# Product-key stage: which engine copies the later gate groups out of PSUM, and the order of the first loads

## The diff under test

The first table block is issued ahead of the iota and the scores, and the second between the scores and the residual store. Groups planned up to one block after the last selection piece, rounded up to whole batches of four groups, are copied by ScalarE as before; the others are copied by VectorE, after its low parts of the next block. The plan puts the last selection piece in block 35, which gives `by_act` = 44: groups 44 to 95 (52 of the 96) go to VectorE. Its copies have a semaphore of their own, and those who wait for copied groups wait for both counts.

```diff
--- before.py
+++ after.py
@@ -2574,6 +2574,9 @@
     last_piece = SEL_PIECES - 1
     n_rows = 2 * PEER_SLOTS
     rows_chosen = at[("sel", 0, last_piece)]
+    per_batch = G_BATCH // G_TOK
+    selected_by = at[("sel", NT - 1, last_piece)]
+    by_act = per_batch * -(-sum(1 for b in group_at if b <= selected_by + 1) // per_batch)
     with Stage(nc, "peer") as st:
         raw = st.sb("raw", [P, PR_RAW, 2 * D])
         high = st.sb("high", [P, 2, 2 * D], F32R)
@@ -2610,10 +2613,20 @@
             [st.sem(f"{x}{s}") for s in range(2)] for x in ("gelu_stored", "staged_out", "g_in", "a_in"))
         product_done, c_high_done, c_low_done, tile_summed, added, stored = (
             st.sem(x) for x in ("product_done", "c_high_done", "c_low_done", "tile_summed", "added", "stored"))
-        idx_done, row_used, dots_gelu, coef_done, h_out, h_back, gated, minus_done, distance = (
+        idx_done, row_used, dots_gelu, coef_done, h_out, h_back, gated, minus_done, distance, group_taken_dve = (
             st.sem(x) for x in ("idx_done", "row_used", "dots_gelu", "coef_done", "h_out", "h_back", "gated", "minus_done",
-                                "distance"))
+                                "distance", "group_taken_dve"))
         row_in = [st.sem(f"row_in{s}") for s in range(ROW_RING)]
+
+        def groups_taken(engine, count):
+
+            engine.wait_ge(group_taken, min(count, by_act))
+            if count > by_act:
+                engine.wait_ge(group_taken_dve, count - by_act)
+
+        def staged_part(n):
+            batch, part = divmod(n, per_batch)
+            return staged[:, batch % 2, :, part * G_TOK:(part + 1) * G_TOK]
 
         def used(engine, q):
 
@@ -2626,17 +2639,21 @@
 
             @block.sync
             def _(sp):
+                def load_down(q):
+                    sp.dma_start(raw[:, q % PR_RAW, :], io["peer_down_t"][q].rearrange("p j k c -> p (j k c)")
+                                 ).then_inc(raw_in[q % PR_RAW], 16)
+
+                load_down(0)
                 sp.dma_start(select.iota[:, :], io["c_iota128"].partition_broadcast(P)).then_inc(select.iota_in, 16)
                 sp.dma_start(sc[:, :], score_dram[SEL_TILES[0]]).then_inc(select.sc_in, 16)
+                load_down(1)
                 sp.dma_start(h_dram.rearrange("t p d -> p t d"), h[:, 0:DENSE, :]).then_inc(h_out, 16)
                 for q in range(PEER_BLOCKS + 6):
-                    if q < PEER_BLOCKS:
+                    if 2 <= q < PEER_BLOCKS:
                         if q >= PR_RAW:
                             sp.wait_ge(low_done, 2 * (q - PR_RAW + 1))
                         if q < PAIRS:
-                            sp.dma_start(raw[:, q % PR_RAW, :],
-                                         io["peer_down_t"][q].rearrange("p j k c -> p (j k c)")
-                                         ).then_inc(raw_in[q % PR_RAW], 16)
+                            load_down(q)
                         else:
                             b = q - PAIRS
                             sp.dma_start(raw[:, q % PR_RAW, :].rearrange("p (j d) -> p j d", j=2),
@@ -2654,7 +2671,7 @@
                     for n in range(G_BATCHES):
                         per = G_BATCH // G_TOK
                         if group_at[n * per + per - 1] + 4 == q:
-                            sp.wait_ge(group_taken, (n + 1) * per)
+                            groups_taken(sp, (n + 1) * per)
                             sp.dma_start(g_dram[:, :, n, :].rearrange("g p c -> p g c"),
                                          staged[:, n % 2, :, :].rearrange("p (g k) t -> p g (k t)", g=G_LOADS)
                                          ).then_inc(staged_out[n % 2], 16)
@@ -2738,7 +2755,7 @@
                     pe.wait_ge(onehot_done, n + 1)
                     pe.wait_ge(gated, G_TOK * (n + 1))
                     if n >= 2:
-                        pe.wait_ge(group_taken, n - 1)
+                        groups_taken(pe, n - 1)
                     for t in range(G_TOK):
                         last = pe.matmul(ps[:, 4 + n % 2, t * P:(t + 1) * P], onehot[:, n % AB_RING, 0, t, :],
                                          onehot[:, n % AB_RING, 1, t, :], start=True, stop=True)
@@ -2768,7 +2785,7 @@
                                     spread_group(group_no[("g", i, n[0])])
                     assert not tasks
                 pe.wait_ge(gelu_done, 2 * PAIRS)
-                pe.wait_ge(group_taken, G_GROUPS)
+                groups_taken(pe, G_GROUPS)
                 for b in range(PAIRS):
                     q = PAIRS + b
                     pe.wait_ge(high_done, 2 * (q + 1))
@@ -2820,14 +2837,13 @@
                                            ).then_inc(minus_done, 1)
                             act.copy(turned[:, i % 2, 0:3, :],
                                      ps[:, 6, 0:3 * P].rearrange("p (w c) -> p w c", w=3)).then_inc(turn_taken, 1)
-                        elif task[0] == "g":
+                        elif task[0] == "g" and group_no[task] < by_act:
                             n = group_no[task]
-                            batch, part = divmod(n, G_BATCH // G_TOK)
+                            batch = n // per_batch
                             act.wait_ge(group_done, n + 1)
                             if batch >= 2:
                                 act.wait_ge(staged_out[batch % 2], 16 * (batch // 2))
-                            act.copy(staged[:, batch % 2, :, part * G_TOK:(part + 1) * G_TOK],
-                                     ps[:, 4 + n % 2, :].rearrange("p (t k) -> p k t", t=G_TOK)
+                            act.copy(staged_part(n), ps[:, 4 + n % 2, :].rearrange("p (t k) -> p k t", t=G_TOK)
                                      ).then_inc(group_taken, 1)
                         elif task[0] == "sel" and task[2] == last_piece:
                             i = task[1]
@@ -2876,6 +2892,15 @@
                         dve.wait_ge(c_high_done, b + 1)
                         dve.tensor_tensor(c_low[:, b % 2, :, :], a_tile[:, b % 2, :, :],
                                           c_high[:, b % 2, :, :].bitcast(F32), ALU.subtract).then_inc(c_low_done, 1)
+                    for task in (plan[q - 1] if 1 <= q <= PAIRS else ()):
+                        if task[0] == "g" and group_no[task] >= by_act:
+                            n = group_no[task]
+                            batch = n // per_batch
+                            dve.wait_ge(group_done, n + 1)
+                            if batch >= 2:
+                                dve.wait_ge(staged_out[batch % 2], 16 * (batch // 2))
+                            dve.tensor_copy(staged_part(n), ps[:, 4 + n % 2, :].rearrange("p (t k) -> p k t", t=G_TOK)
+                                            ).then_inc(group_taken_dve, 1)
                     for task in plan[q]:
                         kind = task[0]
                         if kind == "sel":
```

## The computation

```python
def _peer(hn, w_query, sub_keys, expert_down, expert_up):
    q = (hn @ w_query).reshape(b, s, PEER_HEADS, 2, PEER_QUERY_DIM // 2)
    sc = jnp.einsum('bshcd,hckd->bshck', q, sub_keys).astype(F32)
    v1, i1 = lax.top_k(sc[..., 0, :], PEER_TOPK)
    v2, i2 = lax.top_k(sc[..., 1, :], PEER_TOPK)
    cand = (v1[..., :, None] + v2[..., None, :]).reshape(b, s, PEER_HEADS, PEER_TOPK * PEER_TOPK)
    cidx = (i1[..., :, None] * PEER_N_KEYS + i2[..., None, :]).reshape(b, s, PEER_HEADS, PEER_TOPK * PEER_TOPK)
    top, pos = lax.top_k(cand, PEER_TOPK)
    idx = jnp.take_along_axis(cidx, pos, axis=-1)
    gate = jax.nn.softmax(top, axis=-1)
...
    def one_block(args):
        hb, ib, gb = args
        u = expert_down[ib]
        act = jax.nn.gelu(jnp.einsum('bld,blhkd->blhk', hb, u), approximate=False)
        coef = (gb * act.astype(F32)).astype(hb.dtype)
        vv = expert_up[ib]
        return jnp.einsum('blhk,blhkd->bld', coef, vv)
```

## Where the time went without the edit

| what | us |
|---|---|
| median of 3 runs | 4643.57 (4641.76 to 4646.04) |
| the profiled execution's own time | 4640.46 |
| its span in the profile | 4638.6 |
| PE busy | 4065.5 (88%) |
| DVE busy | 3028.2 (65%) |
| ACT busy | 2307.7 (50%) |
| POOL busy | 953.2 (21%) |
| mean granted TensorE clock | 0.943 of full |

### One profiled run, no edit

How to read it: one execution, slowest core, us unless ns; L and a number is a source line. 1 busy time by engine, 2 the same in 40 slices (tenths; PEclk the granted TensorE clock), 3 DMA queues, 4 the chain that set the end, 5 groups by cost and what they waited for, 6 DMA issues and landing times. The chain is left out here.

```text
span 4638.6 us, 60015 instructions
## 1 busy us (share of the span) xinstructions
PE 4065.5 (88%) x22760; PEld 3242.3 (70%) x22760; DVE 3028.2 (65%) x3735; ACT 2307.7 (50%) x2970; POOL 953.2 (21%) x475
## 2 busy tenths in 40 slices
PE   6887669999999999998599689687879998999999
PEld 5776546565665655665478678677778888888877
DVE  4253478888888888886356432343279876678885
ACT  3322146666666667665244245222234999733332
POOL 2111100000000000000222221222001133457662
PEclk8898779999999999999799899898989999999999
DMA  2222179999999999997223321321265789999995
GB/s 84 64 65 75 41 266 357 363 367 364 367 355 359 366 362 366 352 361 282 88 92 99 122 83 52 118 80 63 93 228 203 229 282 322 354 369 365 371 358 215
DMA packets 507130, 1090.16 MB, mean 235 GB/s; under 512 B 23634, under 2 KB 209234, under 8 KB 494648
## 3 DMA queue, kind: packets, MB, share of 16 engines
q1 hardware_dynamic: 466376, 944.35, 57.0%
q0 software_dynamic: 40560, 143.16, 8.7%
HBM read 1005.24 MB, written 82.17 MB: 234 GB/s over the span
## 5 line engine op out<-in xcount | busy, mean ns | idle before, releaser
L1585 DVE TENSOR_TENSOR ffn_low<-ffn_raw,ffn_high 128x2048 fp32r<-128x2048 f32 (+1 forms) x576 | 1189.6, 2109 | 260.8 <-ACT ffn_high L1538 260.8
L1538 ACT CAST ffn_high<-ffn_raw 128x2048 fp32r<-128x2048 f32 (+1 forms) x576 | 986.7, 1765 | 415.7 <-DMA ffn_raw<-in_w_gate 140.0
L2803 ACT CAST peer_high<-peer_raw 128x1024 fp32r<-128x1024 f32 x256 | 255.7, 1047 | 454.0 <-PE peer_ps L2785 271.9
L2872 DVE TENSOR_TENSOR peer_low<-peer_raw,peer_high 128x1024 fp32r<-128x1024 f32 x256 | 326.8, 1317 | 199.5 <-ACT peer_high L2803 199.0
L287 PE MATMUL peer_ps<-peerbuf_hnT_high,peer_high 128*128 128x384 f32 x1024 | 359.6, 351 | 32.6 <-ACT peer_high L2803 30.1
L289 PE MATMUL peer_ps<-peerbuf_hnT_low,peer_high 128*128 128x384 f32 x1024 | 349.4, 341 | 0.0
L288 PE MATMUL peer_ps<-peerbuf_hnT_high,peer_low 128*128 128x384 f32 x1024 | 349.1, 341 | 0.0
L1432 POOL DMA_INDIRECT scratch_h<-ffn_result,ffn_y_rows x16 | 46.3, 2895 | 1345.0 <-DVE ffn_result L1577 1345.0
L287 PE MATMUL ffn_gate_p<-ffn_high,ffn_x_high 128*66 128x512 f32 (+1 forms) x768 | 289.9, 377 | 19.0 <-DVE ffn_low L1585 19.0
L287 PE MATMUL ffn_up_p<-ffn_high,ffn_x_high 128*66 128x512 f32 (+1 forms) x768 | 288.7, 376 | 7.7 <-DVE ffn_low L1585 7.7
L287 PE MATMUL ffn_down_p<-ffn_high,ffn_t_high 128*66 128x512 f32 x704 | 279.9, 398 | 14.2 <-DVE ffn_low L1585 14.2
(11 more groups left out here) (517 smaller groups left out, 9761.2 us busy)
## 6 DMA issues: line engine op xcount, KB each, us to landing
ffn_raw<-in_w_gate SPq DMA_DIRECT2D x80, 2048.0 KB, 9.6
ffn_raw<-in_w_up SPq DMA_DIRECT2D x80, 2048.0 KB, 10.0
ffn_raw<-in_w_down SPq DMA_DIRECT2D x80, 2048.0 KB, 10.7
peer_raw<-in_peer_down_t SPq DMA_DIRECT2D x64, 1024.0 KB, 6.4
peer_raw<-in_peer_up_t SPq DMA_DIRECT2D x64, 1024.0 KB, 8.0
scratch_a<-peer_gelu SPq DMA_DIRECT2D x64, 384.0 KB, 7.4
scratch_g<-peer_spread SPq DMA_DIRECT2D x24, 1024.0 KB, 10.9
peer_spread<-scratch_g SPq DMA_DIRECT2D x16, 1536.0 KB, 12.2
```

The costliest lines, as they stand in the source:

```text
L1538: act.copy(half_of(high, q, h), half_of(raw, q, h)).then_inc(high_done, 1)
L1585: dve.tensor_tensor(half_of(low, q, h), half_of(raw, q, h), half_of(high, q, h).bitcast(F32), ALU.subtract).then_inc(low_done, 1)
L2803: act.copy(high[:, q % 2, cols], raw[:, q % PR_RAW, cols]).then_inc(high_done, 1)
L2872: dve.tensor_tensor(low[:, q % 2, cols], raw[:, q % PR_RAW, cols], high[:, q % 2, cols].bitcast(F32), ALU.subtract).then_inc(low_done, 1)
```

## Measured

Run time stayed within half a per cent, down by 0.2%.

| | us |
|---|---|
| before, median of 10 runs | 4645.50 (4641.76 to 4649.52) |
| after, median of 10 runs | 4636.36 (4627.51 to 4641.46) |
| ratio, 95% interval | 0.998 (0.9971 to 0.9989) |
| profiled execution of after: own time, span | 4636.50, 4634.7 |

The change saves 9.1 us (about 5 to 13 by the interval). The forecast was 4621 us in a range of 4609 to 4633, so the direction was right and most of the expected gain is missing.

The account below looks back on a forecast made before the run. The prediction took PE to become the limit at 11.6 us a block and allowed 12.2. From 4643.6 us it subtracted 7 for the start and 16 for the gate groups, giving 4620.6, predicted as 4621, range 4609 to 4633.

Parts of the forecast that it names:

- The start, forecast at 7 us: Product-key stage's first loads: with the first table block asked for first, both chains start 6 to 8 us earlier; 7 taken.
- The engines' needs without the copies on ScalarE: Blocks 37 to 54, per block: ScalarE needs 10.5 us, PE 11.6, and VectorE 10.5 with three copies at some 0.68.
- PE as the limit: Down blocks with gate groups: PE becomes the slowest engine, at 11.6 us a block.
- I take 12.2 us a block: Down blocks with gate groups: each takes 12.2 us, a saving of 0.9 x 18 = 16 us.
- a late third group: Down blocks: copies now sit behind VectorE's low parts, so PE's third group may still wait; no separate size given.
- the forecast's own worst case: Down blocks: dearer PSUM copies, an inherited wait and DMA-late stores make 13.6 us a block, 4652 in all; slower 0.04.
- DMA 0.97 busy as a ceiling: Down blocks: DMA is already 0.97 busy at 328 GB/s; 4 MB a block in 11.6 us would need over 360.
- Nothing behind refuses the shift: After the down blocks: the saving is kept, as the up blocks run relative to the last down block.

## Looking back

### Why the prediction was wrong

**The main cause of the outcome.** The change gains 9.1 us, and in the trace it comes from the start: 7.65 us there, and nothing in the twenty blocks that the copies were to speed up (266.0 us against 265.9 from the first cast of block 36 to that of block 56). With the new load order alone the kernel was 7.8 us faster. The other half, 52 of 96 gate groups copied by VectorE in place of ScalarE, made most blocks shorter, from 13.2 to about 11.2 us, and then lost it again in one block out of four, which took 19 to 21 us. In that block VectorE's copy opens a staging buffer 11.5 us after the buffer's last content was sent to DRAM, and that store has not landed: the four stores of this kind took 18.5 to 20.0 us and held VectorE for 31.0 us in all. In the kernel before, the same four took 10.5 to 10.6 us and once 14.3, against 12.5 us until ScalarE was free for the copy. With four staging buffers in place of two the long blocks vanished and the twenty blocks took 233.3 us. With four buffers and the copies on ScalarE they took 265.2. So both are needed: the copies moved, and the buffers to hold what is under way.

**The start, forecast at 7 us: right.** The first table block ahead of the scores and the store brought the first cast from 14.26 to 6.61 us after the stage's first issue, 7.65 us. Scores second did no harm. What the forecast did not name is that ScalarE's first cast now waits for the small iota table, which is asked for behind the block: the block landed after 4.85 us and the table 1.7 us later.

**The engines' needs without the copies on ScalarE (10.5 us ScalarE, 11.6 PE, 10.5 VectorE a block) and PE as the limit: right in kind, PE 0.4 us too long.** With four buffers the blocks ran at 11.0 to 11.3 us with PE busy throughout, and the copy on VectorE cost 683 ns where 680 was assumed.

**"I take 12.2 us a block": the step that failed.** The forecast put 0.6 us above PE's 11.6 for a late third group and for DMA at 0.97 of its share; blocks without a stall ran at 11.0 to 11.3, so neither set the time. The term that did was a store of gates landing late, which had nothing in the sum and half a microsecond a block in the forecast's own worst case. It measured 31.0 us over four blocks, and the average came out at 13.3 us a block (266.0 over 20), the old pace. Two things were missed. The buffer is wanted sooner when the blocks get shorter, 11.5 us after the issue in place of 12.5. And the landing does not stay: it went from 10.5 to 14.3 us up to 18.5 to 20.0, the greater part of the stall. That comes with the faster pace and not with the stall, as with four buffers, where nothing waits, the stores in the same place took 15.7 to 18.9 us. What runs beside them is the likely reason. In the first 10.5 us after such a store (the one sent at 3833.52 before, at 3816.62 after) the gathered rows took 0.93 MB before and 1.40 MB after, with about 330 GB/s in all in both, and the next block's load of 1 MB was issued 12.3 us after the store before, when it had landed, and 10.3 us after it with the change. No run kept the pace and took that traffic away, so this reason stays open. That the landing sets the wait is shown: storing half the bytes with two buffers brought the four landings to 13.8 to 18.6 us, each wait to the landing less 11.5 us, and the twenty blocks to 250.0 us.

**What the trace before could tell.** The kernel before waited 1.8 us for one such store in 170 us, and had it, 14.28 us long, on its chain. That was the sign that this wait was near. It was not enough for the size: with the landings of before, one of the four would have missed 11.5 us, by 3 us.

**DMA 0.97 busy as a ceiling: wrong evidence.** The forecast held that 4 MB in 11.6 us "would need over 360" GB/s and used it as a brake. With four buffers the same transfers ran at up to 389 GB/s, at a share of 1.04. There was room for more bytes in all, though a single store landed later. The Trainium skill, Perfetto Trace Analysis, section Identifying the Most-Contended Engine, advises judging DMA by HBM utilization, its throughput against the peak, and not by occupancy, since 16 engines make occupancy misleading; these two figures agree with it.

**"Nothing behind refuses the shift": not contradicted.** Blocks 56 to 65 took 75.68 us in both traces. With four buffers the start (7.4 us) and the twenty blocks (32.6) make 40.0 us and the median fell by 38.9, so nearly all of it reached the end. The profiles of before and after differ by 6.7 us behind block 65, but six other profiles lie between them, so no cause is claimed. What the copies are worth with two buffers is open too: alone they gave 0 to 12 us (ratio 0.9987, 0.9974 to 1.0), with their twenty blocks at 260.9 us in one trace, against 266.0 in the trace of the full change.

### What to carry to other kernels

A ring of buffers that empties by DMA has a budget, the time from a store's issue to the reuse of its buffer, and the budget shrinks when the loop gets faster. Before a loop is made faster, put the landing time of each transfer beside its own budget, transfer by transfer. A median misleads: in the kernel before it was 15.1 us between 3790 and 3960, but those were mostly stores with over 20 us to go, while of the four with 12.5 us three landed after 10.5. Do not take the landing as fixed either: here it rose to 18.5 to 20.0 us when the blocks went from 13.2 to 11.2 us. A wait of 1.8 us on a store, or a store on the chain that is longer than a loop turn, is the sign that the ring should grow with the change. The Trainium skill, Perfetto Trace Analysis, section Optimization Strategy, says that a gap which repeats over a stretch, on the engine that should be saturated, can mean that there are too few buffers for the next tile; here it repeated every fourth block, and two more buffers removed it.

### What the runs showed of the hardware that was not expected

The DMA share is no measure of room: 328 GB/s at 0.97 before, 389 GB/s at 1.04 with four buffers, for the same kinds of transfer. A store of 1 MB from SBUF to DRAM in pieces of 512 bytes took 14.5 us in the median from issue to landing between 3790 and 3960 of the kernel after, and a load of 1 MB 9.4 us; over the whole stage it was 12.7 us (9.3 to 21.4) against 7.1. Stores at the same place in the loop landed after 10.5 to 14.3 us at 13.2 us a block (the kernel before) and after 15.7 to 20.0 us at 11.2 us a block (the kernel after, and the one with four buffers). SyncE itself can stand on an issue: the load at 3826.96 held it for 4.93 us where 0.33 is usual, so that the stores behind it went out later; that load and those stores held up no engine in this stretch.
